# Halo rows of four channel chunks stacked on the partitions, with one block diagonal matmul for four

**Trace summary.** The page is one execution under the profiler, slowest core; times in us unless marked ns, Lnnn a source line. Parts: engine busy times, 40 slices in busy tenths (PEclk is TensorE's granted clock), DMA queues, the critical chain, the costliest instruction groups (busy, mean ns, idle before and its releaser), DMA issues.

```text
span 4891.8 us, 76549 instructions; the slowest of 8 cores (4870.3 to 4891.8 us)
## 1 busy us (share of the span) xinstructions
PE 4761.3 (97%) x25140; PEld 2379.9 (49%) x25140; DVE 2965.5 (61%) x4744; ACT 2117.3 (43%) x4524; POOL 1126.3 (23%) x1812
## 2 busy tenths in 40 slices
PE   4999999999999999999999999999999999999999
PEld 2645656555544445444454444544444444444444
DVE  5647757567564565646656475664756557565573
ACT  4633656426543244423455234542445324453242
POOL 2123122122121312223121221212213122121210
PEclk8999999999999999999999999999999999999999
DMA  6859636786576863849658597287956877466860
GB/s 111 131 62 126 96 48 97 76 119 105 90 128 76 123 102 49 128 48 140 93 110 123 75 128 96 48 104 100 135 85 121 104 101 117 56 94 79 123 95 35
DMA packets 861883, 474.49 MB, mean 97 GB/s; under 512 B 428340, under 2 KB 791092, under 8 KB 861490
## 3 DMA queue, kind: packets, MB, share of 16 engines
q0 software_dynamic: 622480, 344.19, 55.7%
q1 hardware_dynamic: 239010, 125.39, 11.4%
HBM read 741.85 MB, written 18.19 MB: 155 GB/s over the span
## 4 chain that ended last, share of the span: by engine, by line
PE 88%; DVE 4%; issue 3%; DMA 3%; POOL 1%; ACT 1%; DVEq 0%; SPq 0%; ACTq 0%; POOLq 0%
PE pp L361 25%; PE pp L297 24%; PE pp L303 23%; PE pp L323 11%; PE pp L345 2%; DMA ring<-ffn_w_up 2%; PE pp L410 1%; DVE act L666 1%; POOL rr L937 1%; PE pp L397 1%; PE pp L390 1%; DVE act L686 0%; DVE ab L801 0%; DVE ab L804 0%; POOL ss L934 0%
## 5 line engine op out<-in xcount | busy, mean ns | idle before, releaser
L297 PE MATMUL pp<-u,ring 128*128 128x512 bf16 (+3 forms) x6336 | 1362.9, 358 | 41.6 <-DVE act L751 19.1
L303 PE MATMUL pp<-u,ring 128*128 128x512 bf16 (+3 forms) x6336 | 1360.1, 358 | 0.0
L361 PE MATMUL pp<-wd,act 128*128 128x512 bf16 (+1 forms) x5764 | 1261.0, 379 | 0.0
L520 ACT ACTIVATE ab<-pp,par 128x512 f32<-128x512 f32 (+3 forms) x792 | 505.3, 640 | 1024.0 <-PE pp L297 1023.2
L729 DVE SCALAR_TENSOR_TENSOR ab<-pp,par,ab 128x511 f32<-128x511 f32 (+3 forms) x792 | 547.3, 691 | 645.1 <-ACT ab L520 643.2
L297 PEld LDWEIGHTS pp<-u,ring 128*128 128x128 bf16 x6336 | 620.6, 98 | 652.8 <-issue 60.7
L303 PEld LDWEIGHTS pp<-u,ring 128*128 128x128 bf16 x6336 | 622.9, 98 | 605.8 <-issue 10.7
L361 PEld LDWEIGHTS pp<-wd,act 128*128 128x128 bf16 (+1 forms) x5764 | 560.3, 98 | 662.3 <-issue 2.1
L950 POOL DMA_DIRECT2D ring<-ffn_w_up x352 | 310.3, 889 | 1702.9 <-PE pp L303 1391.2
L323 PE MATMUL pp<-u,ring 128*128 128x512 bf16 (+3 forms) x3456 | 668.9, 356 | 2.6 <-DVE act L808 1.9
L666 DVE SCALAR_TENSOR_TENSOR act<-pp,rr,gain 128x1024 f32<-128x1024 f32 x258 | 330.8, 1282 | 436.5 <-POOL rr L937 434.6
(11 more groups left out here) (81 smaller groups left out, 2789.4 us busy)
## 6 DMA issues: line engine op xcount, KB each, us to landing
ring<-ffn_w_up POOLq DMA_DIRECT2D x352, 512.0 KB, 11.8
wd<-ffn_w_down POOLq DMA_DIRECT2D x176, 512.0 KB, 21.3
ring<-sc_w_in POOLq DMA_DIRECT2D x192, 256.0 KB, 14.3
gain<-gains SPq DMA_DIRECT2D x56, 512.0 KB, 7.1
h<-x SPq DMA_DIRECT2D x32, 512.0 KB, 4.1
wd<-sc_w_out POOLq DMA_DIRECT2D x32, 512.0 KB, 12.7
out<-h SPq DMA_DIRECT2D x32, 512.0 KB, 2.7
pw<-pws SPq DMA_DIRECT2D x7, 512.0 KB, 9.7
```

Of the source, the lines that this page charges most:

```text
L297: y = pe.matmul(pp[p][:, 0:n], lhsT=sv[:, 0, c, jj * 128:(jj + 1) * 128], rhs=u[:, c, lo:hi], start=(c == 0), stop=(c == KC - 1))
L303: y = pe.matmul(pp[p][:, 512:512 + n], lhsT=sv[:, 1, c, jj * 128:(jj + 1) * 128], rhs=u[:, c, lo:hi], start=(c == 0), stop=(c == KC - 1))
L361: y = pe.matmul(pp[p][0:nr, 512 * hf:512 * (hf + 1)], lhsT=act[:, j, c0:c0 + nr], rhs=wd[:, j, 512 * hf:512 * (hf + 1)], start=(j == 0), s ...
L520: ac.activation(out=abuf[x % 4][:, 0:n], in_=pp[p][:, 0:n], func=AF.Copy, scale=fc_ap(l, 2, j)).then_inc(*tick("tap", g, l, j, t))
```

**Timings so far.**

| | before |
|---|---|
| median of 3 runs | 4891.76 us (4891.5 to 5344.77) |
| profiled execution | 4893.4 us, span 4891.8 us on the slowest core |
| spans of the cores | 4870.3 to 4891.8 us |
| mean granted clock of TensorE, by core | 0.991 to 0.994 |
| TensorE (PE) busy | 4761.3 us, 97% of the span |
| DVE / ACT / POOL busy | 61% / 43% / 23% |
| chain that ended last | PE 88%, DVE 4%, issue 3%, DMA 3% |
| `halo<-act` transfers, 30 KB each | 98, median 2.3 us from issue to landing |
| `halo<-hs` transfers, 30 KB each | 12, median 5.4 us from issue to landing |
| PE idle before L390, released by DVE L697 (low part) | 30.2 us in 15 times |

**Task.**

```python
POOL_WINDOWS = (2, 4, 8, 16)     # trailing window per channel group of 256

def pool_mixer(h, w_group, scale):
    hf = h.astype(jnp.float32).reshape(Bsz, L, N_POOL_GROUPS, POOL_GROUP_DIM)
    csum = jnp.cumsum(hf, axis=1)
    for g, w in enumerate(POOL_WINDOWS):
        cg = csum[:, :, g]
        prev = jnp.pad(cg, ((0, 0), (w, 0), (0, 0)))[:, :L]
        count = jnp.minimum(pos + 1.0, float(w))[None, :, None]
        outs.append((cg - prev) / count - hf[:, :, g])      # trailing mean minus token
    pooled = jnp.stack(outs, axis=2).astype(h.dtype)
    y = jnp.einsum('blgc,gcd->blgd', pooled, w_group).reshape(Bsz, L, D_MODEL)
    return y * scale

for i in range(DEPTH):
    u = rms_norm(h, norm_g[i, 0])
    m = pool_mixer(u, ...) if i % 2 == 0 else short_conv_mixer(u, ...)
    h = h + rms_norm(m, norm_g[i, 1])
    u = rms_norm(h, norm_g[i, 2])
    h = h + rms_norm(conv_ffn(u, ...), norm_g[i, 3])
```

**Change tried.** The tile `halo` becomes 256 columns wide. The 15 halo rows of chunk `4s + c` and part `q` (high or low) now lie on the partitions `60q + 15c` to `60q + 15c + 14`, in the columns `128s` to `128s + 127`: four chunks side by side on the partitions, 120 in all. `hband` becomes block diagonal: for each half `s`, 64 columns, of which 16 belong to each of four chunks. So one matmul of 64 columns, written to the first 16 columns of four chunks of PSUM, takes the place of four matmuls of 16 columns; it comes last in its bank, and the first matmul of the bank alone has `start`. Each halo send and each fetch from DRAM, of 2 transfers before, is split into 8, one for each part and each `c`. The head (L392, L393) keeps its own matmuls. The tables of the host are laid out anew to match.

```diff
--- before.py
+++ after.py
@@ -33,7 +33,7 @@
 PC_SC = 16
 PC_FC = 64
 NPAR = PC_FC + DEPTH * 3 * JC
-NBAND = 4 * 128 + 4 * 16 + 4 * 2 * 16 + 2 * 4 * 16
+NBAND = 4 * 128 + 2 * 4 * 16 + 4 * 2 * 16 + 2 * 4 * 16
 
 
 def blocks(g):
@@ -149,7 +149,7 @@
         pw = sb("pw", [128, 4, 2, 256], BF16)
         pl = sb("pl", [128, 4, 128], BF16)
         utok0 = sb("utok", [128, D], BF16)
-        halo = sb("halo", [128, D], BF16)
+        halo = sb("halo", [128, 256], BF16)
         par = sb("par", [128, NPAR], F32)
         bands = sb("bands_sb", [128, NBAND], BF16)
         e_in = sb("e_in", [128, DEPTH, JC, 2], F32)
@@ -166,10 +166,10 @@
         abuf = [ab[:, 516 * i:516 * (i + 1)] for i in range(4)]
         wd32 = wd[:, :, :].rearrange("p j d -> p (j d)").bitcast(F32)
         band = bands[:, 0:512].rearrange("p (w n) -> p w n", w=4)
-        hband = bands[:, 512:576].rearrange("p (w n) -> p w n", w=4)
-        mband = bands[0:NMETA, 576:704].rearrange("p (w q n) -> p w q n", w=4, q=2)
-        wband = bands[:, 704:768].rearrange("p (w n) -> p w n", w=4)
-        vband = bands[0:NMETA, 768:832].rearrange("p (w n) -> p w n", w=4)
+        hband = bands[:, 512:640].rearrange("p (s c n) -> p s c n", s=2, c=4)
+        mband = bands[0:NMETA, 640:768].rearrange("p (w q n) -> p w q n", w=4, q=2)
+        wband = bands[:, 768:832].rearrange("p (w n) -> p w n", w=4)
+        vband = bands[0:NMETA, 832:896].rearrange("p (w n) -> p w n", w=4)
 
         def t32(g, b):
             if b < 0:
@@ -201,6 +201,10 @@
             if c < 4:
                 return act[:, 16 + c, col(g, b):col(g, b) + nr]
             return pl[:, c - 4, 0:nr]
+
+        def halo_rows(q, c):
+            r0 = 60 * q + 15 * c
+            return halo[r0:r0 + 15, :].rearrange("t (s n) -> t s n", s=2)
 
         def hrow(g, b):
             return h[0:rows_of(b), slot_of(g, b), :]
@@ -380,6 +384,7 @@
                     edge = wband if b > 0 else vband
                 for c in range(KC):
                     w = c // 2
+                    s = c // 4
                     o = pp[pool_pair(g, l)][:, 128 * c:128 * (c + 1)]
                     if b < 0:
                         pe.matmul(o[:, 0:NMETA], lhsT=hi[:, c, :], rhs=mband[:, w, 0, :], start=True, stop=False)
@@ -387,14 +392,15 @@
                         pe.matmul(o[:, 0:NMETA], lhsT=lo[:, c, :], rhs=mband[:, w, 1, :], start=False, stop=False)
                         y = pe.matmul(o[:, 0:NMETA], lhsT=lo[:, c, :], rhs=mband[:, w, 0, :], start=False, stop=True)
                     else:
-                        pe.matmul(o, lhsT=hi[:, c, :], rhs=band[:, w, :], start=True, stop=False)
+                        pe.matmul(o, lhsT=hi[:, c, :], rhs=band[:, w, :], start=(head or c % 4 == 0), stop=False)
                         if head:
                             pe.matmul(o[:, 0:16], lhsT=hi0[:, c, :], rhs=edge[:, w, :], start=False, stop=False)
                             pe.matmul(o[:, 0:16], lhsT=lo0[:, c, :], rhs=edge[:, w, :], start=False, stop=False)
-                        else:
-                            pe.matmul(o[:, 0:16], lhsT=halo[:, 128 * c:128 * (c + 1)], rhs=hband[:, w, :],
-                                      start=False, stop=False)
-                        y = pe.matmul(o, lhsT=lo[:, c, :], rhs=band[:, w, :], start=False, stop=True)
+                        y = pe.matmul(o, lhsT=lo[:, c, :], rhs=band[:, w, :], start=False, stop=head)
+                        if not head and c % 4 == 3:
+                            edges = pp[pool_pair(g, l)][:, 512 * s:512 * (s + 1)].rearrange("p (c n) -> p c n", c=4)
+                            y = pe.matmul(edges[:, :, 0:16], lhsT=halo[:, 128 * s:128 * (s + 1)], rhs=hband[:, s, :, :],
+                                          start=False, stop=True)
                     if c % 4 == 3:
                         y.then_inc(*tick("pt", g, l, b, c // 4))
 
@@ -1092,8 +1098,9 @@
                     else:
                         sp.wait_ge(*done("hzero"))
                     for q in range(2):
-                        sp.dma_start(out=halo[16 * q:16 * q + 15, :].rearrange("p (c n) -> p c n", c=8),
-                                     in_=srcs[q]).then_inc(*tick("halo", g, l, b, by=16))
+                        for c in range(4):
+                            sp.dma_start(out=halo_rows(q, c), in_=srcs[q][:, c::4, :]).then_inc(
+                                *tick("halo", g, l, b, by=16))
                 if (b == 7 or b < 0) and g in (0, 2):
                     for q in range(2):
                         sp.dma_start(out=hs_d[l // 2, 1 if b < 0 else 0, q].rearrange("p (c n) -> p c n", c=8),
@@ -1106,8 +1113,10 @@
                 which = 1 if g == 2 else 0
                 sp.wait_ge(*(done("hst", 0, l, -1) if g == 2 else done("hst", g - 1, l, 7)))
                 for q in range(2):
-                    sp.dma_start(out=halo[16 * q:16 * q + 15, :], in_=hs_d[l // 2, which, q]).then_inc(
-                        *tick("halo", g, l, -1, by=16))
+                    for c in range(4):
+                        sp.dma_start(out=halo_rows(q, c),
+                                     in_=hs_d[l // 2, which, q].rearrange("t (s c n) -> t s c n", s=2, c=4)[
+                                         :, :, c, :]).then_inc(*tick("halo", g, l, -1, by=16))
 
             def pw_load(g, l):
                 prev = (g, 0, 7) if l == 2 else (g - 1, 2, 7)
@@ -1222,7 +1231,8 @@
     par[:, PC_SC:PC_SC + 48] = np.asarray(sc_conv, np.float32).reshape(2 * 3, KC, 128).transpose(2, 0, 1).reshape(128, 48)
     par[:, PC_FC:] = np.asarray(ffn_conv, np.float32).reshape(DEPTH * 3, JC, 128).transpose(2, 0, 1).reshape(128, DEPTH * 3 * JC)
     band = np.zeros((128, 4, 128), np.float32)
-    hband = np.zeros((128, 4, 16), np.float32)
+    hband = np.zeros((128, 2, 4, 16), np.float32)
+    tails = np.zeros((15, 4, 16), np.float32)
     mband = np.zeros((128, 4, 2, 16), np.float32)
     k = np.arange(128)[:, None]
     n = np.arange(128)[None, :]
@@ -1231,8 +1241,11 @@
         kk = np.arange(15)[:, None] - 15
         nn = np.arange(16)[None, :]
         hb = np.where(nn - kk < w, 1.0 / w, 0.0)
-        hband[0:15, q] = hb
-        hband[16:31, q] = hb
+        tails[:, q] = hb
+        for c in (2 * q, 2 * q + 1):
+            for part in range(2):
+                r0 = 60 * part + 15 * (c % 4)
+                hband[r0:r0 + 15, c // 4, c % 4] = hb
         km = np.arange(16)[:, None]
         m = np.where((nn - km >= 0) & (nn - km < w), 1.0 / np.minimum(nn + 1.0, w), 0.0) - (nn == km)
         m = m.astype(np.float32)
@@ -1240,8 +1253,8 @@
         mband[0:16, q, 1] = m - _bf16(m)
     wband = np.zeros((128, 4, 16), np.float32)
     vband = np.zeros((128, 4, 16), np.float32)
-    wband[113:128] = hband[0:15]
-    vband[1:16] = hband[0:15]
+    wband[113:128] = tails
+    vband[1:16] = tails
     bands = np.concatenate([z.reshape(128, -1) for z in (band, hband, mband, wband, vband)], axis=1)
     return par, np.ascontiguousarray(bands)
 
```

**Forecast.** The prediction took the kernel to be bound by TensorE, busy 97% of the span. Saving 0.16 us in each of 56 blocks, 9 us in all, with no TensorE wait expected from longer sends, gave 4883 us, range 4872 to 4897.

**After the run.** Slower: a run takes 0.62% more time than it did.

The changed kernel takes 4924.29 us (median of 5 runs) where the kernel before takes 4891.85 us (median of 5 on the same chip): ratio 1.0062, 95% interval 1.0048 to 1.0076, about 32 us slower. The forecast was 4883 us with a range of 4872 to 4897 us. The spans of the two profiled executions are 4922.7 and 4891.8 us.

A forecast was written before the change was run, and what follows sets the result against it.

The forecast's parts named there:

- What the change does to the matmuls: Pooling on TensorE: eight halo matmuls holding 0.22 us a block become two holding 0.06 us, saving 0.16 us a block.
- the price of an issue: SyncE's queue: 0.45 us estimated per 30-piece transfer, so a send of eight takes 3.6 us instead of 1.8.
- this way to slower: Issues keep 0.88 us: send 7.0 us, T 0.7 us late, stores and loads 4.3; TensorE loses 1 us in 50 blocks: 4940 us.
- the slack of the T in the middle of a stage: Send starts at 700.28, VectorE's T at 708.89; a landing 5.9 us after the start is still early.
- TensorE is never idle around the poolings: The 56 poolings run between the down projection's matmuls, with TensorE, busy 97% of the span, never idle around them.
- all that the matmuls save is on the path: All of the 9 us saved counts, except in the few blocks where TensorE waits for VectorE's low part.

**Why the prediction was wrong.**

Forecast were 4883 us, 9 us faster than before; the kernel became 32 us slower. Where single runs are given here, a time is the median of the four cores of one die, by which the kernel before takes 4881 us and the changed one 4911 us.

What the change does to the matmuls was read rightly. Seen by the distance of their starts and not by their durations, four halo matmuls of 16 columns took about 0.11 us and the one of 64 columns takes 0.03 us; a block's pooling went from 1.09 to 0.96 us, which is 7.3 us in 56 blocks, where 9 us had been forecast.

The step that failed is the price of an issue. The forecast took the 0.88 us of a transfer of 120 pieces, guessed 0.45 us for one of 30 pieces, and so came to 3.6 us for a send in eight transfers. The guess let the price fall with the number of pieces, and no row bore it out. Measured, an issue with 30 pieces takes 0.868 us, and a send 7.3 us. That this was the failing step is shown by running the changed kernel with four transfers a send, half of the halo rows left out: 3.64 us on SyncE's queue, just the length that was forecast, and 4878.1 us against 4879.6 us for the kernel before on that chip. The Trainium skill, in "Perfetto Trace Analysis", section "What 'DMA-bound' means", says that the window of a DMA on its issuing engine is descriptor generation and not data movement; the trace agrees that it is not data movement, as the window stayed at 0.87 us when the bytes fell from 30 to 7.5 KB, but it stayed so although the pieces fell to a quarter as well.

The main cause of the 32 us is the last halo send of each of seven stages, that of block 6. Its eight issues take 7.3 us, and the last transfer lands 8.4 us after the send began. VectorE's product T of block 6 waits for that landing, because it overwrites the rows being read. In the last block of a stage, unlike in the others, VectorE makes the low bf16 part of the block only after this T, and the pooling on TensorE needs that part. Before, the T stood 5.4 us after the start of its send in the first stage and about 6.3 us in the others, so a landing after 8.4 us comes 2 to 3 us too late. TensorE has about 6.5 us of work left in the first stage and then stands: 6.7 us where it stood 3.4. Over the seven stages the waits before the last block grow by 17.5 us and new ones of 10.8 us stand one block earlier, 28.2 us together. With the eight transfers alone put into the kernel before, it took 34.6 us more; with the eight kept everywhere but in that one send of a stage (three quarters of the halo rows of the last block left out), the changed kernel took 4878.8 us, 2 us less than the kernel before. So the long sends in the middle of a stage, 42 of them, are nearly free: there the block's period went from 11.46 to 11.32 us. The T of a middle block starts 8.8 to 10.7 us after the send begins, and so after the landing; only that of the first block of a stage is held by the landing, for 1.5 to 2.2 us, and no wait of TensorE of 0.8 us or more follows there.

The forecast had named this way to slower, an issue that keeps its 0.88 us whatever it carries, and priced it at 4940 us, outside its range and without a chance of its own. Its first half was close: 7.0 us for a send and a landing after 9.3 us, where 7.3 and 8.4 us were measured. Its second half was not: it spread 1 us over each of 50 blocks, read from the middle of a stage, and the loss lies at the seven ends, 4 us of wait and 1.7 us of clock at each. Its 4940 us also leave out the 9 us that the matmuls were to save (4892 + 50 - 9 = 4933); that the measured time lies between it and the forecast is no merit of its account. The forecast looked at the slack of the T in the middle of a stage alone, and said that TensorE is never idle around the poolings. At the end the order is another: TensorE goes from the last down projection to the up units, no down projection stands between the poolings of blocks 6 and 7, and TensorE already waited there 2.9 to 3.5 us in every stage, most of the 30.2 us that the table of the kernel before has for the low part.

A term was missing: the clock. Before, the granted clock was at 0.50 (1.2 GHz) for some us after three of the seven waits at the ends of stages, after the change after all seven; in the 10 us behind each wait this is 11.6 us more, read from one core of each kernel. Before, of the six waits of 2.9 to 3.0 us two were followed by the low clock and four were not, and the one of 3.45 us was; after the change all seven, of 4.3 us and more, were, and so was one of the new waits, of 2.0 us. The Trainium skill, in "TensorE: Matmul & The Clock Gate", section "What's actually happening", has an idle TensorE at 1.2 GHz and a busy one at 2.4 GHz; the trace agrees, with a granted clock of 0.50 behind these waits, and of 1.00 behind the four others of the kernel before.

And not all that the matmuls save is on the path, as had been said. With two transfers a send (three quarters of the halo rows left out), where no halo came late, the changed kernel was 3.2 us faster, not 7.3: TensorE arrives earlier at the ends of the stages and waits there 3 us more for VectorE. So even with issues for nothing the change was worth less than a tenth of a per cent.

Making the low part before the T in the last block, with all eight transfers, took 4901.4 us and gave back 9 of the 30 us. The waits on the low part went back to 31.7 us, near the 30.2 us of before, so it is VectorE's order that hands the late transfer on. But the gating product of the first up unit, which VectorE makes next and which frees a PSUM pair, then came late: TensorE waited 29.7 us for it, where it waited 20.4 us on the same core of the changed kernel, and the low clock stayed in all seven stages. That the remaining 20 us are these two is argued from the trace of one core, not shown by a run of its own.

**What to carry to other kernels.**

Before a transfer is split, measure two issues of the same form and different size on the queue in question: if they take the same time, as 0.88 and 0.87 us here, the price is by the issue, and the queue of the issuing engine has to be counted like an engine, number of issues times that price. Then look for who waits for the last landing, at the ends of the stages as well as in the middle; the list of waits names the places where an engine already stands, and there a landing past the slack is paid in full, here with a low clock behind it. A saving on TensorE ahead of such a place is worth only what the engine it waits for can follow.

**What was new of the hardware.**

- The issue of a transfer on SyncE's queue took 884 ns in the median (867 at the least) for 15 rows of 8 pieces of 256 bytes, and 868 ns (867 at the least) for 15 rows of 2 pieces. The fetch from DRAM took 535 ns in the median when a row was copied whole (2 KB), and 829 ns when it was copied as two pieces. So in the sends neither bytes nor pieces set the price; that it is the form of the pattern is a reading of these four figures, not tested further.
- A matmul of 64 columns that writes 16 columns in each of four chunks of PSUM held TensorE for 0.03 us, as one of 16 columns did. The Trainium skill, in "TensorE: Matmul & The Clock Gate", section "Wait — 56ns, not 53.3ns?", says that matmuls never start closer than about 25 ns however few their columns are; the trace agrees, with 0.03 us at 16 columns and at 64, and 0.055 us at 128.
